# Three reorderings at the front of an attention loop: second sampled key set, first compressed exponentials, two reciprocals

### What is the reference?

```python
def nsa_attend(q, gates, q_pos, ctx, kw, vw, w_pos):
    kc, vc, c_end, ks, vs, overlap = ctx
    ...
    s_c = jnp.einsum('bqghd,bcgd->bghqc', q, kc).astype(f32) * ATTN_SCALE
    p_c = masked_softmax(s_c, c_end[None, :] <= q_pos[:, None])
    o_c = jnp.einsum('bghqc,bcgd->bqghd', p_c.astype(vc.dtype), vc)
    ...
    p_s = masked_softmax(s_s, (s_pos <= q_pos[None, None, :, None])[:, :, None])
    o_s = jnp.einsum('bghqk,bgqkd->bqghd', p_s.astype(v_sel.dtype), v_sel)
    ...
    return g[..., 0:1] * o_c + g[..., 1:2] * o_s + g[..., 2:3] * o_w
```

### What does the change do?

ScalarE runs the exponentials of units 0 and 1 ahead of those of compressed block 0. TensorE makes the second sampled set at the end of unit 1's turn, where it stood at the end of unit 0's, and ScalarE's copy of it moves with it. VectorE takes the reciprocals of units 0 and 1 ahead of the maximum of compressed block 1; before, one stood behind that maximum and one behind the subtraction that follows it.

```diff
             # ScalarE
-            cmp_exp(0)
             exps(0, None)
             exps(1, None)
+            cmp_exp(0)
             compressed_values()
             compressed_sampled(0)
...
-                if u == 0:
+                if u == 1:
                     compressed_sampled(1)
...
             # VectorE
             masked(1, 0)
             masked(1, 1)
+            one_over_sum(0, None)
+            one_over_sum(1, None)
             largest(1)
-            one_over_sum(0, None)
             below_largest(1)
-            one_over_sum(1, None)
             compressed_values()
             cmp_scale(0)
...
             # TensorE
-                if u == 0:
+                if u == 1:
                     sampled_keys(1)
```

### What does the profiler show before the change?

The page is one execution under the profiler, slowest core; times in us unless marked ns, Lnnn a source line. Parts: engine busy times, 40 slices in busy tenths (PEclk is TensorE's granted clock), DMA queues, the critical chain, the costliest instruction groups (busy, mean ns, idle before and its releaser), DMA issues.

```text
span 1601.2 us, 31460 instructions
## 1 busy us (share of the span) xinstructions
PE 1566.9 (98%) x12506; PEld 1532.8 (96%) x12506; DVE 1009.6 (63%) x1644; ACT 721.4 (45%) x1321; POOL 321.6 (20%) x742
## 2 busy tenths in 40 slices
PE   8999899988999999999999999999999999999999
PEld 8999788868999999999999999999999999999999
DVE  3346788874887445534567787868873455355684
ACT  4445677863454334313334537744443333144352
POOL 4702344520055012102210000002530121022000
PEclk9999999998999999999999999999999999999999
DMA  7646000043222222232232222242222222222322
GB/s 258 157 95 234 1 1 1 14 175 104 73 86 93 93 80 93 80 95 91 80 104 93 80 80 80 85 132 70 90 88 93 82 90 93 81 92 93 104 67 96
DMA packets 42635, 148.01 MB, mean 92 GB/s; under 512 B 6432, under 2 KB 8752, under 8 KB 42176
## 3 DMA queue, kind: packets, MB, share of 16 engines
q1 hardware_dynamic: 36864, 125.58, 24.7%
q0 software_dynamic: 5632, 20.48, 3.9%
HBM read 140.57 MB, written 9.10 MB: 93 GB/s over the span
## 4 chain that ended last, share of the span: by engine, by line
PE 88%; DVE 7%; ACT 3%; issue 2%; DMA 0%; POOL 0%; ACTq 0%; DVEq 0%; SPq 0%
PE PS L2098 77%; PE PS L2262 2%; PE PS L2149 1%; PE PS L2150 1%; PE PS L2224 1%; DVE SMALL L1399 1%; ACT ARENA L867 1%; PE PS L2395 1%; DVE PTSL L1239 1%; DVE LO L491 1%; PE PS L2215 1%; DVE X L1705 1%; PE PS L2216 1%; DMA RAW<-in_w_stream 0%; PE PS L2248 0%
## 5 line engine op out<-in xcount | busy, mean ns | idle before, releaser
L2098 PE MATMUL PS<-XH,HI 128*128 128x272 f32 (+1 forms) x1936 | 407.1, 291 | 9.6 <-DVE XL L1239 8.7
L2098 PE MATMUL PS<-XH,LO 128*128 128x272 f32 (+1 forms) x1936 | 403.6, 289 | 0.0
L2098 PE MATMUL PS<-XL,HI 128*128 128x272 f32 (+1 forms) x1936 | 402.7, 289 | 0.0
L485 ACT ACTIVATE HI<-RAW 128x1024 fp32r<-128x1024 f32 x223 | 235.2, 1057 | 251.8 <-PE PS L2098 228.0
L491 DVE TENSOR_TENSOR LO<-RAW,HI 128x1024 fp32r<-128x1024 f32 x223 | 274.1, 1230 | 104.6 <-ACT HI L485 102.5
L2098 PEld LDWEIGHTS PS<-XH,HI 128*128 128x128 f32 x1936 | 307.4, 189 | 11.0 <-DVE LO L491 8.7
L2098 PE MATMUL PS<-GH,HI 128*128 128x272 f32 (+1 forms) x1504 | 313.8, 290 | 0.9 <-DVE LO L491 0.6
L2098 PE MATMUL PS<-GH,LO 128*128 128x272 f32 (+1 forms) x1504 | 311.2, 288 | 0.0
L2098 PE MATMUL PS<-GL,HI 128*128 128x272 f32 (+1 forms) x1504 | 310.6, 288 | 0.0
L2098 PEld LDWEIGHTS PS<-XL,HI 128*128 128x128 f32 x1936 | 306.2, 189 | 0.1
L2098 PEld LDWEIGHTS PS<-XH,LO 128*128 128x128 f32 x1936 | 304.9, 189 | 0.0
(11 more groups left out here) (384 smaller groups left out, 1901.3 us busy)
## 6 DMA issues: line engine op xcount, KB each, us to landing
RAW<-in_w_stream SPq DMA_DIRECT2D x223, 512.0 KB, 3.4
ARENA<-in_cache_cmp POOLq DMA_DIRECT2D x32, 128.0 KB, 3.3
out_win_old<-in_win_copy POOLq DMA_DIRECT2D x1, 4064.0 KB, 17.5
X<-in_x SPq DMA_DIRECT2D x4, 544.0 KB, 7.4
X<-in_x POOLq DMA_DIRECT2D x1, 2176.0 KB, 9.1
ARENA<-in_cache_sel POOLq DMA_DIRECT2D x16, 128.0 KB, 3.3
ARENA<-in_cache_win POOLq DMA_DIRECT2D x4, 512.0 KB, 5.7
SEL<-in_cache_sel SPq DMA_DIRECT2D x16, 128.0 KB, 2.0
```

Of the source, the lines that this page charges most:

```text
L485: nc.scalar.activation(HI[:, s * CH:(s + 1) * CH], RAW[:, (c % RAWS) * CH:(c % RAWS + 1) * CH], ACT.Copy).then_inc(hi_ready, 1)
L2098: ins = mm(PS[0:rows, b + h, 0:width], w[:, 0:rows], cols(part, h), start=first and len(parts) == 2 and n == 0, stop=last and len(parts) == 1)
```

### What were the times without the change?

| what | value |
|---|---|
| median of three runs | 1602.41 us (1597.08 to 1604.38) |
| the profiled execution's own time | 1602.79 us |
| its span in the trace | 1601.2 us |
| TensorE busy | 1566.9 us (98% of the span) |
| VectorE busy | 1009.6 us (63%) |
| ScalarE busy | 721.4 us (45%) |
| GpSimd busy | 321.6 us (20%) |
| mean granted TensorE clock | 0.994 of full speed |

### What happened to the run time?

About level: a run takes 0.13% more time than it did.

| | before | after |
|---|---|---|
| median of 22 runs each | 1601.06 us (1597.08 to 1604.38) | 1603.34 us (1600.22 to 1606.73) |
| the profiled execution's own time | 1602.79 us | 1605.61 us |
| its span | 1601.2 us | 1604.0 us |
| TensorE busy | 1566.9 us | 1568.6 us |
| mean granted TensorE clock | 0.994 | 0.991 |

The kernel became slower by a little: the ratio of after to before is 1.0013, with a 95% interval of 1.0007 to 1.0019, which is 2.1 us (1.1 to 3.0). The two traces differ by 2.8 us of span. The traced execution of after is one of the slowest of its kernel, with the lowest mean clock of the 22 (0.991).

A forecast was written before the change was run, and what follows sets the result against it. Most of the kernel was taken as bound by TensorE, busy 98% of the span; the front's gain ends soon and the moved set adds 0 to 0.7 us from unit 4, giving 1602.6 us, 8 in 10 between 1598 and 1607.

The forecast's parts named there:

- GpSimd's first scaling: Attention loop's front: with VectorE's first reciprocal near 166.5 instead of 167.10 us, GpSimd scales unit 0 about 0.6 us earlier.
- unit 2's maximum: VectorE's queue, behind the value split and compressed scaling: stays at 171.2 us, give or take 0.1, ending the early gain.
- the second reciprocal: VectorE, now ahead of a maximum: may wait some 0.2 us for its exponentials, using up a 0.26 us gap.
- the moved set: TensorE's queue, now ahead of unit 4's scores: 1.97 us long, making unit 4 onward 0 to 0.7 us later.
- 1.3 us of slack: Unit 4: scores end about 2 us later, some 1.3 us of it slack, as exponentials wait for their maximum until 176.02 us.
- the change leaves TensorE's pauses as they are: TensorE behind the front: the half-speed stretch follows pauses that the change leaves, so it was expected to stay.
- the half-speed stretch near 185 to 192 us: TensorE behind the front, granted clock 0.50: expected to stay; some 6 us at half speed.
- The strongest way to the other side: Behind the front: shorter pauses keep TensorE's clock full, giving back about 3 us; kernel ends at 1599 us, under 0.5%.

### Why was the prediction right in its range and wrong in its sum?

The main cause of the measured 2.1 us is TensorE's clock, which the new order lets fall once more, ahead of work that everything behind it waits for. With the second sampled set moved one unit later, TensorE had almost nothing to do between 168 and 172 us (busy 0.86 of 4 us). The granted clock fell from 1.00 to 0.50, the lower of its two levels, and the transposes of the compressed block, the set, and the start of unit 4's scores ran at half speed; the set took 3.62 instead of 1.97 us. Unit 4's exponentials then began 3.13 us later than before, counted from the loop's first maximum. When the pause was filled with 1.97 us of matmuls whose result is not needed, and nothing else was altered, the clock stayed at 1.00 there and this delay at unit 4 shrank from 3.13 to 0.62 us. The Trainium skill, on its page "TensorE: Matmul & The Clock Gate", section "What's actually happening", says that a gate sets TensorE's clock by how busy the engine has been of late, and that it has two levels. The trace agrees: windows that lie wholly on one side of a change read 1.00 or 0.50.

Point by point:

- The prediction said that the exponentials and reciprocals, started earlier, would bring GpSimd's first scaling forward by 0.6 us, and that this gain would end at unit 2's maximum, which would stay where it was within 0.1 us. The gain did come and end there: the scaling came 0.72 us earlier (2.54 instead of 3.26 us behind the first maximum). Unit 2's maximum came 0.18 us later (7.26 instead of 7.08), a little more than was allowed; the second reciprocal waited 0.39 us where 0.2 was estimated. With these two moves alone the kernel took 1602.05 us beside 1601.95 of before, a ratio of 1.0000 (0.9991 to 1.0009).
- It said that the moved set would cost 0 to 0.7 us from unit 4 on, since 2 us in the queue meet 1.3 us of slack. As the price of the place in the queue that was right: with the clock kept up the delay was 0.62 us, and some 0.2 us of this belongs to the other two moves, which alone cost 0.21 us.
- The step that failed is the duration put into that sum: the set was costed at the 1.97 us of its old place. Behind it lies the statement that the change leaves TensorE's pauses as they are. It does not: where the set was taken out, the pause ahead of the compressed block's transposes grew from 0.25 to 1.98 us, the clock fell in it, and behind it the set takes 3.62 us. The prediction did look at the clock, but only at the half-speed stretch near 185 to 192 us that was already in the trace. It asked whether that one would stay (it did, 6.8 us at half in both traces), and not whether the new order makes another one. The term left out is 2.51 us at unit 4.
- The strongest way to the other side, that the change would shorten the pauses, spare a fall of the clock and end at 1599 us, saw that pauses and clock decide, but had the sign wrong: this change lengthened the pauses. With the pause filled the time was 1599.07 us, and the half-speed stretch behind the front 3.4 instead of 6.8 us; that the one explains the other is argued, not shown.
- The time of 1603.34 us lies 0.74 us above the forecast and inside its range, because a front of 25 us has little weight in 1600 us. That it lies so near is partly luck: the forecast added 0.2 us to the 1602.41 us of three executions, and 22 executions put the kernel before at 1601.06 us. As a change, 0 to 0.7 us was forecast and 2.1 us measured.

One thing stays open. The traces show one execution of each kernel, and the mean granted clocks of after's timed executions run from 0.991 to 0.997, so its stretches at half speed differ from one execution to the next. The two stretches of 6.8 us in the trace of after would by themselves take 0.004 off the mean clock; the six of 22 executions that read 0.997 cannot have had both at that length. How often the fall at 171 us happens is not known. Across executions the times point the same way as the traces. At equal readings from 0.994 to 0.997, those of after average 0.3 to 0.8 us above those of before that ran beside the experiments. The rest of the 1.6 us between the two averages goes with after's lower readings (mean 0.9946 against 0.9958).

### What carries over to other kernels?

Independent work in TensorE's queue is also filler that keeps its clock up: before moving it, look at what the engine will do in the hole that it leaves, and cost what comes behind the hole at the clock that the hole brings. Put such work ahead of the wait, not behind it: in this kernel the same set, one unit later but ahead of the wait for VectorE, cost nothing that could be measured (1600.83 us beside 1601.95). And when a trace shows one fall of the clock behind a run of pauses, ask of each reordering whether it makes a second.

### What did the runs show of the hardware that was not expected?

Matmuls whose result is not needed can pay for themselves: the kernel with 32 of them in TensorE's pause has the lowest median of the six (1599.07 us; ratio to before 0.9988, 0.9979 to 0.9997).

The spread of a single kernel's time goes with the mean granted clock. Of the 33 executions of before that ran beside the experiments, the three at 0.994 average 1603.4 us, the twelve at 0.995 1602.4, the nine at 0.996 1601.2, the eight at 0.997 1600.4, and the one at 0.998 took 1598.74. Five of the eleven executions with the pause filled reach 0.999 and average 1598.0 us.

The load of the exponential's table does not wait for the operands of the exponential it stands ahead of: after, it starts at 163.81 us, when the maximum that the exponential needs is about to start (163.82). In both orders the first exponential begins right behind the load's 1.28 us (at 165.39 us before and 165.10 us after), and putting another one first cost no second load: both traces have one load there.
